# Quarter-unit conversions and later expert selections in a two-layer trunk with a top-2-of-8 expert layer

## The chip, the cores and the metric

The kernel runs on one core of a Trainium2 chip. Its time is the device time of one execution in microseconds. TensorE (PE) does the matmuls and transposes, and its weight loads (PEld in the rows) overlap them. VectorE (DVE), ScalarE (ACT) and GpSimd (POOL) work beside it, and SyncE (SP) issues most transfers from memory. The engines run their own instruction streams in the order in which these are written, and wait for each other by semaphores.

## The reference

The trunk has two layers. Each has four groups of attention heads, an output projection and a feed-forward part: dense SwiGLU in layer 0, eight experts of which each token takes two in layer 1. There are 256 tokens of width 1024, in float32.

```python
def reference(x, ...):
    for l in range(2):
        h = rms_norm(x, g_mix[l])
        qa, ka, va, qb, ..., fd = _split_cols(h @ w_in[l])
        ...                                   # four attention variants, each normed, concatenated
        x = x + jnp.concatenate(groups, axis=-1) @ w_out[l]
        h2 = rms_norm(x, g_ffn[l])
        if l % 2 == 0:
            x = x + swiglu(h2, w_ff_gate[0], w_ff_up[0], w_ff_down[0])          # 1024 -> 2816 -> 1024
        else:
            x = x + moe_swiglu(h2, w_router[0], w_exp_gate[0], w_exp_up[0], w_exp_down[0])
def moe_swiglu(h, w_router, w_gate, w_up, w_down):                          # 8 experts, 1024 -> 3584 -> 1024
    top_val, top_idx = lax.top_k(t @ w_router, 2)
    top_w = jax.nn.softmax(top_val, axis=-1)
    ...
    for e in range(8):
        y = y + gates[:, e:e + 1] * swiglu(t, w_gate[e], w_up[e], w_down[e])
```

## The kernel before, in words

A product of float32 matrices is made of three products of rounded values: each factor is split into a high part (the value rounded to PE's fast 32-bit format) and a low part (what the rounding left), and PE adds high x high, high x low and low x high. Activations are split once. Weights are streamed from memory, 2 MB at a time, into one of nine units of on-chip memory, and each such unit has to be split as it comes: `high` on ACT (L1485) copies it, rounded, into a second unit, and `low` on DVE (L2101) subtracts that copy from the original in place. Both work in `PARTS = 2` halves of 128x2048 elements. ACT raises `hi_ready` after each half, DVE waits for it and raises `lo_ready` after its own, and PE waits for `lo_ready` ahead of the first matmul that reads the half (L998, L1022, L1153, L1180, L1197).

The expert layer takes 56 steps, 7 for each of 8 experts. A step has three kinds of unit: gate, up and down (kinds 0, 1, 2), each 512 of the 3584 hidden columns. On this input every expert's tokens fit in 128 slots, so each step's matmuls run once, for 128 slots (`slots_path`). The expert with the fewest tokens fits in 64 slots: its high and low rows share one 128-wide operand, and a product takes two matmuls in place of three. Its seven steps, called small here, are spread through the others: steps 6, 13, 20, 27, 34, 41 and 48. The other 49 are big.

The order of work is written out by hand. In step m the engines do:

- PE: the gate matmuls of m (`half_up(m, 0)`, 24 matmuls of 512 columns, 16 in a small step), in seven steps the index matmuls (below), the up matmuls of m, the down matmuls of step m-1, and the transposes of the hidden values of m.
- ACT: SiLU of the gate result, `high` of gate and up for m+1, rounded hidden values of m, `high` of down for m.
- DVE: `low` of gate for m+1, the product gate x up of m (`hidden`, L2107; in a small step two folds L2313 and a product L2320), `low` of up for m+1, the low part of the hidden values (L2118), `low` of down for m, and last, where the step has one, a selection.

Seven times, for each expert after the first (n = 1 to 7), its tokens have to be fetched. DVE's `select(n)` (L2147) compares the slot numbers with a ramp and writes a one-hot table `sel`, kept in the tile osq. PE's `index(n, m)` (L1113) waits for it and multiplies the table with the token numbers. DVE casts the result to integers (`row_numbers`, L2244, tile picked), GpSimd gathers the rows with an indirect transfer, and PE transposes them in step `ROWS_AT[n]`, two steps ahead of the expert's first. Two tables place these in the stream: `INDEX_AT` is the step in which PE does the index, right behind its gate matmuls, and `SELECT_AT` the step at whose end DVE makes the selection. Worked out from the code, before the change:

| n | 1 | 2 | 3 | 4 | 5 | 6 | 7 |
|---|---|---|---|---|---|---|---|
| selection, end of DVE's step | 1 | 3 | 9 | 17 | 25 | 33 | 42 |
| index, in PE's step | 3 | 5 | 12 | 20 | 28 | 36 | 45 |
| row transposes, step | 4 | 6 | 14 | 22 | 30 | 38 | 47 |

`index_bank` chooses where in PSUM the index result goes: a bank of its own before step 6, later column 0 of the up bank of the other parity.

Of the kernel before, what the change touches and what calls it, by code (L numbers as in the profile page):

```python
# [68 lines left out]
         for g in ORDER}  # L69

FT = 512
PARTS = 2
KP = KD // PARTS


FILLS = [
# [65 lines left out]
GATHERED = [BIG[0], SMALL] + BIG[1:]  # L142
GATHER = {q: n for n, q in enumerate(GATHERED)}
ROWS_AT = {n: AT[q, 0] - 2 for n, q in enumerate(GATHERED) if n}
INDEX_AT = {n: max(m - 2, ROWS_AT.get(n - 1, 2) + 1) for n, m in ROWS_AT.items()}
SELECT_AT = {n: max(m - 3, INDEX_AT.get(n - 1, 1)) for n, m in INDEX_AT.items()}
READ_AT = {AT[q, STEPS_OF - 1] + 1: q for q in range(E - 1)}
assert [READ_AT[m] for m in sorted(READ_AT)] == list(range(E - 1))
assert all(ROWS_AT[n] < INDEX_AT[n + 1] for n in range(1, E - 1)) and SELECT_AT[1] > 0
# [42 lines left out]
def trunk(nc, x_in, g_mix, w_in, b_f, g_q, g_k, swa_sinks, rel_bias, g_out, w_out, g_ffn,  # L192
          w_ff_gate, w_ff_up, w_ff_down, w_router, w_exp_gate, w_exp_up, w_exp_down, consts, out):
    with ExitStack() as ctx:
# [273 lines left out]
        def bank(name):  # L468
            return ps[:, 6 + FILL[name] % 2, :]

        def index_bank(m):

            return ps[:, YB[1] if m < AT[SMALL, 0] else 2 * ((m + 1) % 2) + 1, 0:1]

        def pbank(m):
            return ps[:, m % 2, :]

# [35 lines left out]
            k, c = (KD, cols) if kind < 2 else (cols // P, D)  # L513
            return units_r[u][:, 0:k * c].rearrange("p (k c) -> p k c", k=k)

        def part_r(u, q, cols):
            n = KD * cols // PARTS
            return units_r[u][:, q * n:(q + 1) * n]

        def part(u, q, cols):  # L520
            n = KD * cols // PARTS
            return wmem[:, u * UNIT + q * n:u * UNIT + (q + 1) * n]

        def scale_qk(eng, l, gi, g, t):
# [167 lines left out]
        def _(pe):  # L692
# [295 lines left out]
            def gate_up(l, i, step, bufs, src, t, cols, count, kinds=(0, 1)):  # L988


                for kind in kinds:
                    full = (g_full, u_full)[kind]
                    hi, lo = weight(HIGH[l][kind], kind, cols), weight(SETS[l][i][kind], kind, cols)
                    o = ps[:, 2 * bufs + kind, 0:cols]
                    for k in range(KD):
                        if t == 0 and k % KP == 0:

                            pe.wait_ge(lo_ready[kind], step * PARTS + (k // KP + 1))  # L998
                        xhk, xlk = src[0][:, k, t * P:(t + 1) * P], src[1][:, k, t * P:(t + 1) * P]
                        pe.matmul(o, xhk, hi[:, k, :], start=(k == 0), stop=False)  # L1000
                        pe.matmul(o, xhk, lo[:, k, :], start=False, stop=False)
                        mm = pe.matmul(o, xlk, hi[:, k, :], start=False, stop=(k == KD - 1))
                    mm.then_inc(full, count)
# [8 lines left out]
            def down(l, i, step, bufs, t, cols, done, count, first=False, part_of=None):  # L1012

                hi, lo = weight(HIGH[l][2], 2, cols), weight(SETS[l][i][2], 2, cols)
                pe.wait_ge(hl_ready, done)
                blocks = cols // P
                for b in part_of or range(blocks):
                    hhb, hlb = [a[:, bufs, b * P:(b + 1) * P] for a in (hh_r, hl_r)]
                    for half in range(2):
                        part = b * PARTS // blocks + (half if blocks < PARTS else 0)  # L1020
                        if t == 0 and (half == 0 or blocks < PARTS):
                            pe.wait_ge(lo_ready[2], step * PARTS + (part + 1))  # L1022
                        o, c = ps[:, YB[t] + half, :], slice(half * 512, (half + 1) * 512)
                        pe.matmul(o, hhb, hi[:, b, c], start=(first and b == 0), stop=False, skip_group_check=True)  # L1024
                        pe.matmul(o, hhb, lo[:, b, c], start=False, stop=False, skip_group_check=True)  # L1025
                        mm = pe.matmul(o, hlb, hi[:, b, c], start=False, stop=(b == blocks - 1), skip_group_check=True)  # L1026
                if not part_of or blocks - 1 in part_of:
                    mm.then_inc(d_full, count)
# [80 lines left out]
            def index(n, m):  # L1109

                pe.wait_ge(sel_ready, n)
                for t in range(NT):
                    mm = pe.matmul(index_bank(m), sel[:, t, :], con[:, C_TOK + t:C_TOK + t + 1],  # L1113
                                   start=(t == 0), stop=(t == NT - 1))
                mm.then_inc(idx_full, 1)

# [18 lines left out]
            def half_up(m, kind):  # L1135
# [14 lines left out]
                for k in range(KD):  # L1150
                    if kind == 0 and m == 0:
                        pe.wait_ge(gx_dve, k + 1)
                    if k % KP == 0:  # L1153
                        pe.wait_ge(lo_ready[kind], (DENSE_STEPS + m) * PARTS + k // KP + 1)
                    if q == SMALL:
                        both = few_r[:, k, :]
                        pe.matmul(o, both, hi[:, k, :], start=(k == 0), stop=False)
                        mm = pe.matmul(o, both, lo[:, k, :], start=False, stop=(k == KD - 1))
                        continue
                    xhk, xlk = xeh_r[q % 2][:, k, :], xel_r[q % 2][:, k, :]  # L1160
                    pe.matmul(o, xhk, hi[:, k, :], start=(k == 0), stop=False)  # L1161
                    pe.matmul(o, xhk, lo[:, k, :], start=False, stop=False)  # L1162
                    mm = pe.matmul(o, xlk, hi[:, k, :], start=False, stop=(k == KD - 1))  # L1163
# [10 lines left out]
            def few_down(m):  # L1174
# [2 lines left out]
                hi, lo = weight(HIGH[1][2], 2, FT), weight(SETS[1][i][2], 2, FT)  # L1177
                pe.wait_ge(hl_ready, step * 2 + 2)
                for b in range(FT // P):
                    pe.wait_ge(lo_ready[2], step * PARTS + b * PARTS // 4 + 1)  # L1180
                    both = hh_r[:, i, b * P:(b + 1) * P]
                    for half in range(2):
                        o, c = ps[:, YB[1] + half, :], slice(half * 512, (half + 1) * 512)
# [4 lines left out]
            def last_down():  # L1188
# [5 lines left out]
                for half in range(2):  # L1194
                    for b in range(4):
                        if not half:
                            pe.wait_ge(lo_ready[2], step * PARTS + b * PARTS // 4 + 1)  # L1197
                        hhb, hlb = [a[:, bufs, b * P:(b + 1) * P] for a in (hh_r, hl_r)]
                        o, c = ps[:, YB[0] + half, :], slice(half * 512, (half + 1) * 512)
                        pe.matmul(o, hhb, hi[:, b, c], start=False, stop=False, skip_group_check=True)  # L1200
# [70 lines left out]
        def _(act):  # L1271
# [205 lines left out]
            def high(l, i, kind, step, use, cols=FT, first=False, last=False):  # L1477

                act.wait_ge(s_raw[i][kind], (use + 1) * 16)
                if last:  # L1480
                    act.wait_ge(g_full, step * 2 + 2)
                elif not first:
                    act.wait_ge((g_full, u_full, d_full)[kind], step * 2)
                for q in range(PARTS):
                    act.activation(part_r(HIGH[l][0 if last else kind], q, cols), part(SETS[l][i][kind], q, cols),  # L1485
                                   ACT.Copy).then_inc(hi_ready[kind], 1)

            def first_high(l, kind):
# [280 lines left out]
        def _(dve):  # L1769
# [325 lines left out]

            def low(l, i, kind, step, cols=FT, last=False):

                for q in range(PARTS):
                    dve.wait_ge(hi_ready[kind], step * PARTS + (q + 1))
                    u = SETS[l][i][kind]  # L2100
                    dve.tensor_tensor(part_r(u, q, cols), part(u, q, cols),  # L2101
                                      part_r(HIGH[l][0 if last else kind], q, cols), ALU.subtract).then_inc(lo_ready[kind], 1)

            def hidden(bufs, done, count, cols):
                dve.wait_ge(silu_ready, done)
# [135 lines left out]

            def row_numbers(n, m):
                dve.wait_ge(idx_full, n)
                dve.tensor_copy(picked[:, n:n + 1], index_bank(m)).then_inc(idx_ready, 1)  # L2244

            def places():

# [193 lines left out]
```

## Time and profile before

| what | value |
|---|---|
| median of 3 runs | 1421.23 us (1418.99 to 1421.93) |
| the profiled execution's own time | 1421.23 us |
| its span, first to last instruction | 1419.4 us |
| PE busy | 1388.3 us, 98% |
| DVE busy | 1098.6 us, 77% |
| ACT busy | 907.8 us, 64% |
| POOL busy | 98.8 us, 7% |

The span has five parts: attention of layer 0 (to some 145 us), the dense feed-forward (to some 330 us), attention of layer 1 with the router (to some 485 us), the expert layer (to 1411 us) and the last sums. The expert layer has 65% of the time.

Busy time of PE is modelled with overlapping ends, so the distances between starts tell more than durations: two 512-column matmuls start 0.226 us apart there, and a big step lasts 16.8 us. Idle time in a row stands in square brackets with the instruction that ended it. Columns of each view are given with the first group of that view.

### The profile page before, as it was taken

How to read it: one execution, taken by the hardware profiler on the slowest of the kernel's cores; microseconds unless marked ns; L12 is line 12 of the kernel's file. 1: busy time of each engine (PE TensorE's matmuls, PEld its weight loads, DVE VectorE, ACT ScalarE, POOL GpSimd, SP SyncE). 2: the span in 40 equal slices, each digit the busy share in tenths (PEclk: the TensorE clock that was granted, in tenths of full speed). 3: DMA queues.
4: the chain of work that ended last, by engine and by line, in shares of the span. 5: the costliest groups of instructions: out<-in, count | busy, mean ns of one | idle time of the engine just before them, and what ended most of it. 6: DMA issues, size and time to landing. Idle time of an engine off the chain costs nothing. (4 is left out here: it accounts for less than half of the span.)

```text
span 1419.4 us, 16127 instructions
## 1 busy us (share of the span) xinstructions
PE 1388.3 (98%) x6454; PEld 1119.9 (79%) x6454; DVE 1098.6 (77%) x926; ACT 907.8 (64%) x876; POOL 98.8 (7%) x117
## 2 busy tenths in 40 slices
PE   7999999999999999999999999999999999999998
PEld 4885888886886778888878888888878888887886
DVE  3565435543665598998999899998999999889895
ACT  4544434333544477877777787787777777678772
POOL 2040000001042100000000030000000000000110
PEclk9999999999999999999999999999999999999999
DMA  9333555527114599999999999999999999999992
GB/s 356 117 121 132 208 189 200 199 77 270 60 64 174 212 395 393 379 396 395 385 394 395 386 395 394 395 393 394 391 393 395 393 386 393 395 395 393 396 374 91
DMA packets 180674, 435.20 MB, mean 307 GB/s; under 512 B 5556, under 2 KB 10356, under 8 KB 180468
## 3 DMA queue, kind: packets, MB, share of 16 engines
q1 hardware_dynamic: 177540, 423.11, 79.5%
q0 software_dynamic: 3056, 11.02, 2.0%
q8 instruction: 53, 0.87, 0.2%
q14 instruction: 25, 0.20, 0.0%
HBM read 428.33 MB, written 5.78 MB: 306 GB/s over the span
## 5 line engine op out<-in xcount | busy, mean ns | idle before, releaser
L2101 DVE TENSOR_TENSOR unit_rounded<-wmem,unit_rounded 128x2048 fp32r<-128x2048 f32 (+1 forms) x372 | 827.6, 2267 | 101.5 <-ACT unit_rounded L1485 101.3
L1485 ACT ACTIVATE unit_rounded<-wmem 128x2048 fp32r<-128x2048 f32 (+1 forms) x372 | 686.1, 1896 | 123.3 <-PE ps L1163 59.7
L1024 PE MATMUL ps<-unit_rounded,vbuf_rounded 128*128 128x512 f32 x472 | 183.9, 390 | 0.0
L1026 PE MATMUL ps<-unit_rounded,stage_rounded 128*128 128x512 f32 x472 | 183.8, 389 | 0.0
L1025 PE MATMUL ps<-unit_rounded,vbuf_rounded 128*128 128x512 f32 x472 | 183.6, 389 | 0.0
L1161 PE MATMUL ps<-unit_rounded,hT_rounded 128*128 128x512 f32 x448 | 178.1, 398 | 0.0
L1163 PE MATMUL ps<-unit_rounded,hT_rounded 128*128 128x512 f32 x448 | 175.5, 392 | 0.0
L1162 PE MATMUL ps<-unit_rounded,hT_rounded 128*128 128x512 f32 x448 | 175.1, 391 | 0.0
L1161 PE MATMUL ps<-unit_rounded,qkT_rounded 128*128 128x512 f32 x336 | 133.4, 397 | 1.5 <-DVE qkT_rounded L2290 0.8
L1163 PE MATMUL ps<-unit_rounded,qkT_rounded 128*128 128x512 f32 x336 | 131.1, 390 | 0.0
L1162 PE MATMUL ps<-unit_rounded,qkT_rounded 128*128 128x512 f32 x336 | 130.8, 389 | 0.0
L1500 ACT ACTIVATE vbuf_rounded<-ps 128x512 fp32r<-128x512 f32 (+1 forms) x61 | 36.0, 590 | 105.1 <-PE ps L1009 105.1
L1026 PEld LDWEIGHTS ps<-unit_rounded,stage_rounded 128*128 128x128 f32 x472 | 88.6, 188 | 18.4
L1025 PEld LDWEIGHTS ps<-unit_rounded,vbuf_rounded 128*128 128x128 f32 x472 | 88.6, 188 | 18.3
L1024 PEld LDWEIGHTS ps<-unit_rounded,vbuf_rounded 128*128 128x128 f32 x472 | 88.6, 188 | 18.2
L1163 PEld LDWEIGHTS ps<-unit_rounded,hT_rounded 128*128 128x128 f32 x448 | 84.4, 188 | 18.1
L1162 PEld LDWEIGHTS ps<-unit_rounded,hT_rounded 128*128 128x128 f32 x448 | 84.7, 189 | 16.9
L1161 PEld LDWEIGHTS ps<-unit_rounded,hT_rounded 128*128 128x128 f32 x448 | 84.6, 189 | 17.0
L748 PE MATMUL ps<-wmem,hT 128*128 128x256 f32 (+2 forms) x256 | 75.0, 443 | 5.2 <-DMA wmem<-in_w_in_dram 2.5
L1161 PEld LDWEIGHTS ps<-unit_rounded,qkT_rounded 128*128 128x128 f32 x336 | 63.1, 188 | 14.7 <-DVE unit_rounded L2101 1.1
L1163 PEld LDWEIGHTS ps<-unit_rounded,qkT_rounded 128*128 128x128 f32 x336 | 63.1, 188 | 13.6
L1162 PEld LDWEIGHTS ps<-unit_rounded,qkT_rounded 128*128 128x128 f32 x336 | 63.2, 188 | 12.5
(286 smaller groups left out, 1759.7 us busy)
## 6 DMA issues: line engine op xcount, KB each, us to landing
wmem<-in_w_exp_gate_dram SPq DMA_DIRECT2D x56, 2048.0 KB, 11.4
wmem<-in_w_exp_up_dram SPq DMA_DIRECT2D x56, 2048.0 KB, 12.3
wmem<-in_w_exp_down_dram SPq DMA_DIRECT2D x56, 2048.0 KB, 12.6
wmem<-in_w_in_dram SPq DMA_DIRECT2D x4, 3072.0 KB, 17.4
wmem<-in_w_ff_up_dram SPq DMA_DIRECT2D x5, 2048.0 KB, 8.9
wmem<-in_w_ff_gate_dram SPq DMA_DIRECT2D x5, 2048.0 KB, 7.6
wmem<-in_w_ff_down_dram SPq DMA_DIRECT2D x5, 2048.0 KB, 7.6
wmem<-in_w_out_dram SPq DMA_DIRECT2D x4, 2048.0 KB, 7.7
```

The source lines that it names most:

```text
L748: mm = pe.matmul(pbank(m)[:, 0:cols], hT[:, k, t * P:(t + 1) * P], win(l, g)[:, k, c0:c0 + cols], start=(k == 0), stop=(k == KD - 1))
L1024: pe.matmul(o, hhb, hi[:, b, c], start=(first and b == 0), stop=False, skip_group_check=True)
L1025: pe.matmul(o, hhb, lo[:, b, c], start=False, stop=False, skip_group_check=True)
L1026: mm = pe.matmul(o, hlb, hi[:, b, c], start=False, stop=(b == blocks - 1), skip_group_check=True)
L1161: pe.matmul(o, xhk, hi[:, k, :], start=(k == 0), stop=False)
L1162: pe.matmul(o, xhk, lo[:, k, :], start=False, stop=False)
L1163: mm = pe.matmul(o, xlk, hi[:, k, :], start=False, stop=(k == KD - 1))
L1485: act.activation(part_r(HIGH[l][0 if last else kind], q, cols), part(SETS[l][i][kind], q, cols), ACT.Copy).then_inc(hi_ready[kind], 1)
L1500: act.activation(hh_r[:, bufs, 0:cols], ps[:, 2 * bufs, 0:cols], ACT.Copy).then_inc(hh_ready, count)
L2101: dve.tensor_tensor(part_r(u, q, cols), part(u, q, cols), part_r(HIGH[l][0 if last else kind], q, cols), ALU.subtract).then_inc(lo_ready[k ...
```

## The change

The number of parts into which `high` and `low` cut a unit goes from 2 to 4 (128x1024 elements each), PE waits for each quarter, and the index goes to column 64 of the up bank of the other parity in every step. The tables that place selections and indices have other terms.

```diff
-PARTS = 2
-KP = KD // PARTS
+QUARTERS = 4
...
-INDEX_AT = {n: max(m - 2, ROWS_AT.get(n - 1, 2) + 1) for n, m in ROWS_AT.items()}
-SELECT_AT = {n: max(m - 3, INDEX_AT.get(n - 1, 1)) for n, m in INDEX_AT.items()}
+INDEX_AT = {n: max(m - 2, ROWS_AT.get(n - 1, 0) + 1) for n, m in ROWS_AT.items()}
+SELECT_AT = {n: m - 1 for n, m in INDEX_AT.items()}
...
-        def index_bank(m):
-
-            return ps[:, YB[1] if m < AT[SMALL, 0] else 2 * ((m + 1) % 2) + 1, 0:1]
...
-                        if t == 0 and k % KP == 0:
-
-                            pe.wait_ge(lo_ready[kind], step * PARTS + (k // KP + 1))
+                        if t == 0 and k % 2 == 0:
+
+                            pe.wait_ge(lo_ready[kind], step * QUARTERS + (k // 2 + 1))
...
-                    mm = pe.matmul(index_bank(m), sel[:, t, :], con[:, C_TOK + t:C_TOK + t + 1],
+                    mm = pe.matmul(ps[:, 2 * ((m + 1) % 2) + 1, FEW:FEW + 1], sel[:, t, :], con[:, C_TOK + t:C_TOK + t + 1],
                                    start=(t == 0), stop=(t == NT - 1))
...
-                    pe.wait_ge(lo_ready[2], step * PARTS + b * PARTS // 4 + 1)
+                    pe.wait_ge(lo_ready[2], step * QUARTERS + b + 1)
...
-                for q in range(PARTS):
-                    act.activation(part_r(HIGH[l][0 if last else kind], q, cols), part(SETS[l][i][kind], q, cols),
+                for q in range(QUARTERS):
+                    act.activation(quarter_r(HIGH[l][0 if last else kind], q, cols), quarter(SETS[l][i][kind], q, cols),
                                    ACT.Copy).then_inc(hi_ready[kind], 1)
...
-                for q in range(PARTS):
-                    dve.wait_ge(hi_ready[kind], step * PARTS + (q + 1))
+                for q in range(QUARTERS):
+                    dve.wait_ge(hi_ready[kind], step * QUARTERS + (q + 1))
                     u = SETS[l][i][kind]
-                    dve.tensor_tensor(part_r(u, q, cols), part(u, q, cols),
-                                      part_r(HIGH[l][0 if last else kind], q, cols), ALU.subtract).then_inc(lo_ready[kind], 1)
+                    dve.tensor_tensor(quarter_r(u, q, cols), quarter(u, q, cols),
+                                      quarter_r(HIGH[l][0 if last else kind], q, cols), ALU.subtract).then_inc(lo_ready[kind], 1)
```

Worked out from the changed lines, the tables become:

| n | 1 | 2 | 3 | 4 | 5 | 6 | 7 |
|---|---|---|---|---|---|---|---|
| selection, end of DVE's step | 1 | 4 | 11 | 19 | 27 | 35 | 44 |
| index, in PE's step | 2 | 5 | 12 | 20 | 28 | 36 | 45 |

DVE, before, from the down unit of step 42 through the next step. Tile osq holds the selection table (here for n = 7, which takes four instructions), stage_rounded is the low part of the hidden values, obuf the product of gate and up:

```order
L2101 TENSOR_TENSOR unit_rounded<-wmem,unit_rounded 128x2048 [waits high_down_ready] x2
L2147 TENSOR_SCALAR osq<-con 128x128
L2149 TENSOR_SCALAR osq<-con 128x128
L2147 TENSOR_SCALAR osq<-con 128x128
L2149 TENSOR_SCALAR osq<-con 128x128
L2101 TENSOR_TENSOR unit_rounded<-wmem,unit_rounded 128x2048 [waits high_gate_ready] x2
L2107 TENSOR_TENSOR obuf<-ps,obuf 128x512 [waits ffn_up_done,ffn_silu_ready]
L2101 TENSOR_TENSOR unit_rounded<-wmem,unit_rounded 128x2048 [waits high_up_ready] x2
L2118 TENSOR_TENSOR stage_rounded<-ps,vbuf_rounded 128x512 [waits ffn_hidden_high_ready]
```

DVE, after the change, around the same selection, two steps further on; the product and the cast (tile picked) of step 45 are the last rows:

```order
L2113 TENSOR_TENSOR stage_rounded<-ps,vbuf_rounded 128x512 [waits ffn_hidden_high_ready]
L2096 TENSOR_TENSOR unit_rounded<-wmem,unit_rounded 128x1024 [waits high_down_ready] x4
L2142 TENSOR_SCALAR osq<-con 128x128
L2144 TENSOR_SCALAR osq<-con 128x128
L2142 TENSOR_SCALAR osq<-con 128x128
L2144 TENSOR_SCALAR osq<-con 128x128
L2096 TENSOR_TENSOR unit_rounded<-wmem,unit_rounded 128x1024 [waits high_gate_ready] x4
L2102 TENSOR_TENSOR obuf<-ps,obuf 128x512 [waits ffn_up_done,ffn_silu_ready]
L2239 CAST picked<-ps 128x1 [waits row_numbers_summed]
```

The selection stood three DVE steps ahead of the cast that answers it, and stands one ahead now; a unit is four instructions where it was two.

PE, before, between the gate and the up matmuls of step 2:

```order
L1161 MATMUL ps<-unit_rounded,qkT_rounded 128x512
L1162 MATMUL ps<-unit_rounded,qkT_rounded 128x512
L1163 MATMUL ps<-unit_rounded,qkT_rounded 128x512
L1161 MATMUL ps<-unit_rounded,qkT_rounded 128x512 [waits low_up_ready]
L1162 MATMUL ps<-unit_rounded,qkT_rounded 128x512
```

PE, after the change, at the same place (osq is the selection table); the other six indices keep their place in PE's order:

```order
L1156 MATMUL ps<-unit_rounded,qkT_rounded 128x512
L1157 MATMUL ps<-unit_rounded,qkT_rounded 128x512
L1158 MATMUL ps<-unit_rounded,qkT_rounded 128x512
L1108 MATMUL ps<-con,osq 128x1 [waits selection_ready]
L1108 MATMUL ps<-con,osq 128x1
L1156 MATMUL ps<-unit_rounded,qkT_rounded 128x512 [waits low_up_ready]
```

The first index moved from step 3 to step 2.

## Rows read from the trace of the kernel before

**Rows 1.** Windows, part of the expert layer: length, busy us (count), clock, DMA share, GB/s

```profile
600.00:800.00 200.00, 198.66 (x904) 164.03 (x903) 187.61 (x141) 152.97 (x114) 3.95 (x3) 1.00 1.04 393
```

**Rows 2.** Waits of PE's weight loads, 480 to 1420 us: total, times, longest

```profile
PEld ps L1170 <- DVE sq L2320: 5.6, 4, 2.3
PEld ps L1009 <- DVE obuf L2107: 4.6, 3, 2.5
PEld ps L1170 <- DVE obuf L2320: 3.8, 3, 1.6
...
PEld ps L1161 <- DVE unit_rounded L2101: 1.1, 1, 1.1
```

**Rows 3.** Groups by shape, DVE and ACT: busy us, mean ns, idle before

```profile
L2101 DVE TENSOR_TENSOR unit_rounded<-wmem,unit_rounded 128x1024 fp32r<-128x1024 f32 x6 | 7.1, 1222 | 6.7 <-ACT unit_rounded L1485 6.7
L1485 ACT ACTIVATE unit_rounded<-wmem 128x2048 fp32r<-128x2048 f32 x366 | 680.0, 1909 | 113.0 <-PE ps L1163 59.7 <-PE ps L1026 38.1 <-PE ps L1002 9.4
L1485 ACT ACTIVATE unit_rounded<-wmem 128x1024 fp32r<-128x1024 f32 x6 | 6.0, 1052 | 10.4 <-PE ps L1026 7.9 <-PE ps L1002 2.5
```

**Rows 4.** Timeline, a half-size unit in the dense layer: start, length, instruction

```profile
187.29 2.36 DVE L2101 TENSOR_TENSOR unit_rounded<-wmem,unit_rounded 128x1024 fp32r<-128x1024 f32 x2 [6.07 <-ACT unit_rounded L1485]
```

**Rows 5.** Timeline of PEld, where PE's gate matmuls end in the seven steps

```profile
519.42 0.19 PEld L1161 LDWEIGHTS ps<-unit_rounded,qkT_rounded 128*128 128x128 f32 x1
...
571.17 0.64 PEld L1113 LDWEIGHTS ps<-con,osq 128*128 128x128 f32 x4
...
686.01 0.64 PEld L1113 LDWEIGHTS ps<-con,osq 128*128 128x128 f32 x4
...
815.91 0.64 PEld L1113 LDWEIGHTS ps<-con,osq 128*128 128x128 f32 x4
...
945.83 0.64 PEld L1113 LDWEIGHTS ps<-con,osq 128*128 128x128 f32 x4
...
1075.71 0.64 PEld L1113 LDWEIGHTS ps<-con,osq 128*128 128x128 f32 x4
...
1223.81 0.64 PEld L1113 LDWEIGHTS ps<-con,osq 128*128 128x128 f32 x4
```

**Rows 6.** Timeline of DVE, the down unit ahead of those places, and two selections

```profile
518.54 4.48 DVE L2101 TENSOR_TENSOR unit_rounded<-wmem,unit_rounded 128x2048 fp32r<-128x2048 f32 x2
522.94 0.48 DVE L2147 TENSOR_SCALAR osq<-con 128x128 f32<-128x128 f32 x2
...
568.59 4.49 DVE L2101 TENSOR_TENSOR unit_rounded<-wmem,unit_rounded 128x2048 fp32r<-128x2048 f32 x2 [0.94 <-ACT unit_rounded L1485]
...
573.00 0.86 DVE L2290 SCALAR_TENSOR_TENSOR con_rounded<-ps,gT,con_rounded 128x64 fp32r<-128x64 f32 x4
...
683.46 4.49 DVE L2101 TENSOR_TENSOR unit_rounded<-wmem,unit_rounded 128x2048 fp32r<-128x2048 f32 x2 [1.04 <-ACT unit_rounded L1485]
...
815.16 4.49 DVE L2101 TENSOR_TENSOR unit_rounded<-wmem,unit_rounded 128x2048 fp32r<-128x2048 f32 x2 [1.04 <-ACT unit_rounded L1485]
...
944.69 4.47 DVE L2101 TENSOR_TENSOR unit_rounded<-wmem,unit_rounded 128x2048 fp32r<-128x2048 f32 x2
...
1073.98 4.47 DVE L2101 TENSOR_TENSOR unit_rounded<-wmem,unit_rounded 128x2048 fp32r<-128x2048 f32 x2
...
1221.26 4.49 DVE L2101 TENSOR_TENSOR unit_rounded<-wmem,unit_rounded 128x2048 fp32r<-128x2048 f32 x2 [1.04 <-ACT unit_rounded L1485]
```

**Rows 7.** Timeline of PEld, the two longest waits in the expert layer

```profile
1285.14 0.32 PEld L1170 LDWEIGHTS ps<-con,sq 64*128 64x128 f32 x4 [2.32 <-DVE sq L2320]
...
1402.34 0.42 PEld L1009 LDWEIGHTS ps<-con,obuf 128*128 128x128 f32 x4 [2.46 <-DVE obuf L2107]
```

**Rows 8.** Windows behind the first of those waits

```profile
1286.00:1289.40 3.40, 3.40 (x10) 2.62 (x9) 3.40 (x2) 3.40 (x3) 0.00 (x0) 0.50 1.06 394
1289.40:1293.00 3.60, 3.60 (x17) 2.94 (x17) 3.60 (x5) 0.29 (x2) 0.57 (x1) 1.00 1.02 406
```

**Rows 9.** Timeline of ACT, the last unit

```profile
1395.24 3.72 ACT L1485 ACTIVATE unit_rounded<-wmem 128x2048 fp32r<-128x2048 f32 x2 [2.40 <-DMA wmem<-in_w_exp_down_dram]
```

More of the change, by code:

```diff
@@ L514, in weight, with quarter_r, quarter @@
             return units_r[u][:, 0:k * c].rearrange("p (k c) -> p k c", k=k)
-        def part_r(u, q, cols):
-            n = KD * cols // PARTS
+        def quarter_r(u, q, cols):
+            n = KD * cols // QUARTERS
             return units_r[u][:, q * n:(q + 1) * n]
-        def part(u, q, cols):
-            n = KD * cols // PARTS
+        def quarter(u, q, cols):
+            n = KD * cols // QUARTERS
             return wmem[:, u * UNIT + q * n:u * UNIT + (q + 1) * n]
@@ L1019, in down @@
                     for half in range(2):
-                        part = b * PARTS // blocks + (half if blocks < PARTS else 0)
-                        if t == 0 and (half == 0 or blocks < PARTS):
-                            pe.wait_ge(lo_ready[2], step * PARTS + (part + 1))
+                        part = b * QUARTERS // blocks + (half if blocks < QUARTERS else 0)
+                        if t == 0 and (half == 0 or blocks < QUARTERS):
+                            pe.wait_ge(lo_ready[2], step * QUARTERS + (part + 1))
                         o, c = ps[:, YB[t] + half, :], slice(half * 512, (half + 1) * 512)
@@ L1152, in half_up @@
                         pe.wait_ge(gx_dve, k + 1)
-                    if k % KP == 0:
-                        pe.wait_ge(lo_ready[kind], (DENSE_STEPS + m) * PARTS + k // KP + 1)
+                    if k % 2 == 0:
+                        pe.wait_ge(lo_ready[kind], (DENSE_STEPS + m) * QUARTERS + k // 2 + 1)
                     if q == SMALL:
@@ L1196, in last_down @@
                         if not half:
-                            pe.wait_ge(lo_ready[2], step * PARTS + b * PARTS // 4 + 1)
+                            pe.wait_ge(lo_ready[2], step * QUARTERS + b + 1)
                         hhb, hlb = [a[:, bufs, b * P:(b + 1) * P] for a in (hh_r, hl_r)]
@@ L2243, in row_numbers @@
                 dve.wait_ge(idx_full, n)
-                dve.tensor_copy(picked[:, n:n + 1], index_bank(m)).then_inc(idx_ready, 1)
+                dve.tensor_copy(picked[:, n:n + 1], ps[:, 2 * ((m + 1) % 2) + 1, FEW:FEW + 1]).then_inc(idx_ready, 1)
             def places():
```

## The prediction

> **What bounds the kernel now.** I read the windows first. In 200 us of the expert layer PE is busy for 198.7, DVE for 187.6 and ACT for 153.0, at PE's full clock [rows 1]. Memory delivers 393 GB/s there, which looks like a second bound; but ACT, the first to touch a loaded unit, waited 113 us ahead of its 366 conversions of 2048 columns, and 107 of these were for PE, which had to free the rounded copy [rows 3]. So the transfers keep up, and PE sets the pace. Next I read for what PE itself waits. It is little: 5.6 and 3.8 us in the seven small steps, where PE needs the folded product from DVE, 4.6 us in three waits for a product in big steps or at the end, and 1.1 us at the start for the first split unit [rows 2]. Any new wait of PE in this layer is therefore paid in full, and all that finer splitting could give back is a part of these 15.1 us.
>
> **Part 1: four pieces in place of two.** The first piece of a unit on ACT takes 1.05 us where it took 1.91 [rows 3], so where DVE had waited for ACT it starts 0.86 us earlier. Call this g. On DVE a pair of 1024-column pieces takes 2.36 us and one takes 1.22, so the next starts 1.14 after the last [rows 3, 4]. Four make 3 x 1.14 + 1.22 = 4.64 us against 4.49 for two halves [rows 6], so each unit costs DVE 0.15 us more; call it u. In 200 us there are some 12.6 steps (16.8 us for a big one, less for a small one) with three units each: 38 u = 5.7 us, and DVE's 187.6 becomes 193.3 of 200. It stays below PE. ACT pays at most 4 x 1.05 - 3.72 = 0.49 per unit [rows 3, 9], 19 us in the 200, and has 47 idle. So neither becomes the bound on average; what counts is the places where PE waits.
>
> The Trainium skill speaks against small pieces ("VectorE: DVE Perf Modes", section on the TRN2 errata): source reads from on-chip memory pay a fixed latency in each instruction, and many small tiles pay it many times. Its formula for a float32 tensor_tensor, (N + 151)/0.96 ns, agrees with the single durations here (1222 ns) but would, if nothing overlapped, make u 0.31 us. By the Trainium skill's number, an estimate, the sum below would be 5 to 6 us higher. The trace has 1.14 us from start to start and not 1.22, so I keep 0.15.
>
> In a small step DVE waits for ACT ahead of the down unit, then works without a break through two units to the folded product. PE's wait there becomes 0.86 - 2 x 0.15 = 0.56 shorter. At the end of the kernel the last unit comes from memory at 1395.24 [rows 9]; DVE can start g earlier, has finished other work just then, and needs u more: gain 0.65. At the start PE's 1.1 us go, and the product behind it comes earlier: 1.3 us, counted with the first place below.
>
> **Part 2: the selections.** This is the large term. Before, DVE had made each selection two or three steps ahead (n = 1: two) and PE never waited for it: no row of the waits has the index line [rows 2]. After the change six of seven stand at the end of DVE's step m-1, and PE wants them right behind the gate matmuls of m; for n = 1 the selection stays in step 1 and the index moves up to step 2, to the same effect. DVE ends its step m-1 only when it has converted the down unit of m-1, which PE needs a whole up phase later. Behind the waiting index on PE stand the up matmuls of m, the down matmuls of m-1 and everything else; SP's next loads and ACT's next conversions wait for those in turn, so nothing catches up.
>
> For each place: the end of the down unit on DVE [rows 6], plus 0.41 for the selection (0.48 in a row of two instructions, less overlap; 0.96 for n = 7, which has four), minus g if DVE had waited for ACT since its last break, plus u for each unit since, against the time when PE is there [rows 5].
>
> - n = 1, step 2: the first two waits for ACT in this layer both shorten. DVE's chain ends 0.9 earlier than 523.42, at 522.5; PE's up matmuls stood at 519.42. With hand-over and 0.6 for the index itself, which no longer stands in step 3, +3.1 in all. PE arrives 1.3 earlier than before, so it idles 4.4.
> - n = 2, step 5: 573.08 - 0.86 + 0.15 + 0.86 (the gathered rows of n = 1, which come ahead of the selection) + 0.41 = 573.64 against 571.17: +2.5.
> - n = 3, step 12: 687.95 - 0.71 + 0.41 = 687.65 against 686.01: idle 1.6. In the small step that follows PE had waited 1.6 for a DVE held up by the seventeen small instructions of `places`; that wait takes most of it back. Net +0.3.
> - n = 4, step 20, itself small, so PE is there early: 819.65 - 0.71 + 0.41 = 819.35 against 815.91: idle 3.4, of which the step's later wait gives back 0.6: +2.8.
> - n = 5, step 28, behind a small step: DVE has worked without a break for four units: 949.16 - 0.86 + 0.60 + 0.41 = 949.3 against 945.83: +3.5. PE arrives 0.56 earlier, so it idles 4.0.
> - n = 6, step 36: seven units since the break. The old selection of step 33 falls out of this chain: 1078.45 - 0.86 + 1.05 - 0.41 + 0.41 = 1078.6 against 1075.71: +2.9, idle 3.9.
> - n = 7, step 45: 1225.75 - 0.71 + 0.96 = 1226.0 against 1223.81: +2.2.
>
> Together +17.3 us. Against it stand the small steps not yet counted, of steps 41 and 48 (0.56 each), of step 6 (0.1, as a wait for a product follows that keeps the rest), and the end (0.65): -1.9. So the mechanism without the clock gives +15.4.
>
> **Part 3: PE's clock.** PE sat idle for 2.32 us at 1285, and from 1286.0 to 1289.4 the clock was 0.50 of full, the level of 1.2 GHz; 3.4 us at half pace lose 1.7 us of work [rows 7, 8]. After the 2.46 us at 1402 it stayed at 2.4 GHz, and none of the waits of 1.6 us or less was followed by a drop. The new waits are 4.4, 4.0, 3.9 and 3.4 us, longer than any of these, and 2.5 and 2.2, like the two that went either way. Bounds: 0, if none drops the clock, and six times 1.7, 10.2 us, if all do. I take a drop for each of the four long ones and nothing for the others, and take off the one at 1285, whose wait shrinks to 1.8: 3 x 1.7 = +5.1.
>
> The Trainium skill ("TensorE: Matmul & The Clock Gate", section "HAM oscillation — how this bites in real kernels") says that waits ahead of matmuls can return the clock to half each time they occur. A sum by that for all six waits over 2 us would be 3.4 us higher than mine; the trace's 2.46 us wait shows that it need not happen.
>
> **Left out, and what hides it.** PE gets more semaphore waits within a unit (four for two). In the old trace the waits of PE's weight loads name a split unit only once, for the 1.1 us at the start [rows 2]; elsewhere DVE is ahead, and further waits that are already met cost nothing that shows. If it costs 0.01 us each, 300 of them are 3 us. The index result's new column and bank change no count of instructions. The gathers: index n = 1 comes a step earlier; all others keep their step, and PE reads the rows two steps later (for n = 2, one). GpSimd's part follows the later casts, but so does PE. In the dense layer DVE is ahead too. In the attention parts one gate and one up unit are split among the softmax work: ACT at most 0.5 us later for each, DVE 0.15. I count nothing for it; if no slack covers it, it is 2 us over two layers, and a gain of g is possible on the other side.
>
> **The sum.** The profiled execution took 1421.23 us, which is the median of the runs: 1421.2 + 15.4 + 5.1 = 1441.7, so 1442 us, 1.4% slower.
>
> **Rivals.**
> - No clock drop (0.2): the waits are short enough for the granted clock, as the one at 1402 was. 1421.2 + 15.4 = 1436.6.
> - More clock (0.13): all six waits over 2 us drop it, and one lasts longer or the drop falls into a part where DVE then waits on PE and the next selection comes later too: 1421.2 + 15.4 + 6 x 1.7 = 1447, to 1450.
> - Serial pieces (0.05): u is 0.31 us, each chain above grows by its units: 1447 without more clock.
> - Absorbed (0.04): a wait at the index only moves PE's slack. DVE and the transfers run ahead during it and PE's other waits vanish. Against it: there are only 15 us of those, and half lie at places without a selection before them. Then +5: 1426.
> - Faster (0.03): the first quarter reaches DVE so early that the selection is made before PE has done its gate matmuls. It would take a selection 1.6 to 4.4 us earlier at the seven places, and g is 0.86; if DVE's pieces ran ahead by that much, only the gains would be left, 7 x 0.56 + 1.3 + 0.65 = 5.9: 1415. It decides at the point where the down unit of m-1 ends before PE's gate phase of m. Nothing in [rows 5, 6] is on its side.
> - The change of pieces does nothing, since DVE waits for the same copy: that would take g from the sums at five places, some 4 us: within the range.
>
> **How the numbers follow.** The main case has 0.55, and its own range is 1439 to 1445. With the cases on both sides I give 1433 to 1449. Faster or slower means by over 0.2%, about what a measurement of this kernel can tell: faster 0.03, same 0.03, slower 0.94.
>
> **What the changed profile would show.** Seven waits of PE's weight loads at the index line for DVE's selection, none under 1.5 us and the longest at steps 2, 28 and 36, 22 us in total with a longest of some 4.4. Clock windows of 0.50 behind most of the long ones. In the small steps PE's waits for DVE's folded product shorter, near 5 us in total from 9.4. DVE's conversions of 1024 columns at 1.14 us from start to start. The big steps still 16.8 us. I would be wrong if the index line waits for nothing, if PE starts to wait for split units (`lo_ready`) in big steps, which would mean that DVE's 193 of 200 was too near the bound, or if ACT begins to wait for transfers.

## The result and the profile after

The changed kernel takes 1444.14 us (median of 4 runs, 1441.36 to 1444.46), against 1420.11 for the kernel before (1418.95 to 1421.93): a ratio of 1.0164, 95% interval 1.0145 to 1.0182. It is slower by 24 us, where 20.8 had been predicted. Its profiled execution took 1443.86 us, with a span of 1442.1.

The page after, busy time (its lines are numbered five lower than before: L2096 is `low`, L1480 `high`, L1108 the index, L2142 and L2144 the selection):

```profile
PE 1398.3 (97%) x6454; PEld 1125.0 (78%) x6454; DVE 1123.9 (78%) x1298; ACT 941.5 (65%) x1248; POOL 102.4 (7%) x117
```

PE has the same matmuls and is busy 10 us longer. Hold that: the same work at full clock cannot take 10 us more, and the clock rows below account for it.

After, the waits of PE's weight loads from 480 to 1445 us (total, times, longest), against [rows 2]:

```profile
PEld ps L1108 <- DVE osq L2142: 20.0, 6, 4.4
PEld ps L1004 <- DVE obuf L2102: 4.3, 4, 1.7
PEld ps L1165 <- DVE sq L2315: 2.9, 3, 1.8
PEld ps L1108 <- DVE osq L2144: 2.2, 1, 2.2
PEld ps L1165 <- DVE obuf L2315: 1.7, 3, 0.6
```

The index line, absent before, now has seven waits and 22.2 us. The small steps went from 5.6 + 3.8 to 2.9 + 1.7 us, and the 1.1 us for the first split unit are gone. The same seven waits in the timeline of PEld after (start, length, instruction, in brackets the idle time ahead and what ended it), where [rows 5] had no idle time:

```profile
520.62 0.52 PEld L1108 LDWEIGHTS ps<-con,osq 128*128 128x128 f32 x4 [4.36 <-DVE osq L2142]
576.26 0.72 PEld L1108 LDWEIGHTS ps<-con,osq 128*128 128x128 f32 x4 [2.45 <-DVE osq L2142]
694.07 0.52 PEld L1108 LDWEIGHTS ps<-con,osq 128*128 128x128 f32 x4 [1.70 <-DVE osq L2142]
826.32 0.93 PEld L1108 LDWEIGHTS ps<-con,osq 128*128 128x128 f32 x4 [3.52 <-DVE osq L2142]
962.18 0.92 PEld L1108 LDWEIGHTS ps<-con,osq 128*128 128x128 f32 x4 [4.09 <-DVE osq L2142]
1098.02 0.52 PEld L1108 LDWEIGHTS ps<-con,osq 128*128 128x128 f32 x4 [3.92 <-DVE osq L2142]
1249.20 0.52 PEld L1108 LDWEIGHTS ps<-con,osq 128*128 128x128 f32 x4 [2.22 <-DVE osq L2144]
```

After, the timeline of DVE at the fifth of them (n = 5, step 27):

```profile
952.24 4.62 DVE L2096 TENSOR_TENSOR unit_rounded<-wmem,unit_rounded 128x1024 fp32r<-128x1024 f32 x4
956.78 0.41 DVE L2320 TENSOR_TENSOR vbuf_rounded<-ps,vbuf_rounded 128x256 fp32r<-128x256 f32 x1
957.12 4.61 DVE L2096 TENSOR_TENSOR unit_rounded<-wmem,unit_rounded 128x1024 fp32r<-128x1024 f32 x4
961.66 0.47 DVE L2142 TENSOR_SCALAR osq<-con 128x128 f32<-128x128 f32 x2
```

DVE never idles here. It holds the down unit from 957.12 to 961.73, a unit that PE needs a phase later, and the 0.47 us of selection stand behind it; PE had ended its gate matmuls at 958.1. That is the whole loss in one place: a short instruction that is wanted now, queued behind 4.6 us that are not.

After, windows (length, busy us and count of PE, PEld, DVE, ACT and POOL, then granted clock, DMA share, GB/s): the plain stretch of [rows 1], the five stretches behind index waits in which the clock fell, and the one behind the last:

```profile
600.00:800.00 200.00, 197.87 (x903) 162.90 (x903) 192.64 (x214) 160.52 (x192) 2.88 (x3) 1.00 1.03 391
521.50:525.50 4.00, 4.00 (x12) 3.12 (x11) 3.61 (x4) 0.00 (x0) 0.00 (x0) 0.57 1.05 389
576.50:580.00 3.50, 3.50 (x11) 2.89 (x11) 3.50 (x4) 2.21 (x3) 0.00 (x0) 0.51 1.05 407
825.50:832.50 7.00, 6.18 (x17) 5.03 (x18) 5.89 (x8) 3.47 (x5) 0.00 (x0) 0.51 0.98 376
962.00:969.50 7.50, 7.32 (x20) 5.98 (x21) 4.67 (x5) 0.99 (x2) 0.00 (x0) 0.54 0.82 304
1098.50:1102.50 4.00, 4.00 (x13) 3.14 (x13) 4.00 (x4) 0.50 (x1) 0.00 (x0) 0.57 1.03 393
1249.00:1253.00 4.00, 3.80 (x19) 3.19 (x20) 4.00 (x5) 2.89 (x4) 0.00 (x0) 1.00 1.01 401
```

Where the clock fell, to 0.50 or the 1.2 GHz level, PE starts 12 or 13 matmuls in 4 us, and 19 in the last row. Followed window by window, the clock was low for 3.4, 3.4, 6.8, 6.8 and 3.4 us, and PE had work in all but some 0.7 us of these: 23.1 us at half pace, 11.5 us lost, against 1.7 in the expert layer before [rows 8].

How the lost time builds up is read from the first transpose of the hidden values in each step, after minus before (worked out from the two timelines of PE; negative is earlier):

| step | 1 | 2 | 4 | 5 | 7 | 12 | 13 | 20 | 27 | 28 | 34 | 36 | 41 | 45 | 55 |
|---|---|---|---|---|---|---|---|---|---|---|---|---|---|---|---|
| us | -3.1 | 3.2 | 2.7 | 6.6 | 6.4 | 7.9 | 6.9 | 12.9 | 12.3 | 19.4 | 18.4 | 23.8 | 23.2 | 25.3 | 22.5 |

It jumps at the seven index steps 2, 5, 12, 20, 28, 36 and 45 (together +32.2) and falls by 0.5 to 1.0 in most of the small ones, by 1.5 behind step 48, where the kernel before had its lowered clock, and by 0.8 at the end. The kernel with the quarters alone (below) has most of these falls too. Of what the late selections lost, some 0.9 us come back at step 13 and 0.4 at step 34, and little more: hardly anything catches up.

### The profile page after: what moved, and what is told of

Read it like the earlier page. It is cut to its first block and busy times, and to the rows that moved or that the text cites. A ratio compares the mean times of both kernels' runs of the same rounds, so it can differ in the third digit from the quotient of the medians.

```text
span 1442.1 us, 16873 instructions
## 1 busy us (share of the span) xinstructions
PE 1398.3 (97%) x6454; PEld 1125.0 (78%) x6454; DVE 1123.9 (78%) x1298; ACT 941.5 (65%) x1248; POOL 102.4 (7%) x117
## 5 line engine op out<-in xcount | busy, mean ns | idle before, releaser
L2096 DVE TENSOR_TENSOR unit_rounded<-wmem,unit_rounded 128x1024 fp32r<-128x1024 f32 (+1 forms) x744 | 853.0, 1209 | 60.0 <-ACT unit_rounded L1480 59.3
L1480 ACT ACTIVATE unit_rounded<-wmem 128x1024 fp32r<-128x1024 f32 (+1 forms) x744 | 720.4, 1045 | 139.1 <-PE ps L1158 77.4
L1156 PE MATMUL ps<-unit_rounded,qkT_rounded 128*128 128x512 f32 x336 | 135.1, 402 | 0.8 <-DVE qkT_rounded L2285 0.8
L1157 PE MATMUL ps<-unit_rounded,qkT_rounded 128*128 128x512 f32 x336 | 132.8, 395 | 0.0
L1158 PE MATMUL ps<-unit_rounded,qkT_rounded 128*128 128x512 f32 x336 | 132.7, 395 | 0.0
L1156 PEld LDWEIGHTS ps<-unit_rounded,qkT_rounded 128*128 128x128 f32 x336 | 64.3, 191 | 14.0 <-DVE qkT_rounded L2285 1.0
L1158 PEld LDWEIGHTS ps<-unit_rounded,qkT_rounded 128*128 128x128 f32 x336 | 64.2, 191 | 13.9
L1157 PEld LDWEIGHTS ps<-unit_rounded,qkT_rounded 128*128 128x128 f32 x336 | 64.3, 191 | 12.9
## 6 DMA issues: line engine op xcount, KB each, us to landing
wmem<-in_w_exp_gate_dram SPq DMA_DIRECT2D x56, 2048.0 KB, 10.9
wmem<-in_w_exp_down_dram SPq DMA_DIRECT2D x56, 2048.0 KB, 10.9
```

What stands on the lines that cost most here:

```text
L1480: act.activation(quarter_r(HIGH[l][0 if last else kind], q, cols), quarter(SETS[l][i][kind], q, cols), ACT.Copy).then_inc(hi_ready[kind], 1)
L2096: dve.tensor_tensor(quarter_r(u, q, cols), quarter(u, q, cols), quarter_r(HIGH[l][0 if last else kind], q, cols), ALU.subtract).then_inc(l ...
```

## The experiments

Two things had to be told apart, the finer pieces and the late selections, and within the second the wait itself from the clock that falls behind it. Each kernel was timed beside the kernel before on the same chip: the first, the second, the one with n = 5 late and the filled waits on one where the kernel before had 1420.3 us, the other three on one where it had 1419.7. The index's new place in PSUM goes with the late selections in two of them and was not timed alone. Little is left for it to explain: at steps 12 and 45, where the clock stayed up, the changed kernel falls behind by 1.5 and 2.05 us, less than its waits of 1.70 and 2.22.

### The quarters alone

```diff
-PARTS = 2
+PARTS = 4
```

The tables of the kernel before stay. The theory gives a small gain here and the whole loss to the selections; the rival is that four waits and four pieces per unit cost time.

> Four pieces for each unit, with the tables and the index bank of the kernel before. My theory (late selections cost the time, pieces give a little back): no wait of PE at the index line; PE's steps stand earlier by 2.8 us at the first transposes of the expert layer and by some 0.56 at five of the small steps, the half clock at 1286 us goes, the end gives 0.8. Sum about -8 us, 1412 us (1409 to 1415). Rival one (the extra instructions cost time on DVE and ACT): 1424 or more. Rival two (pieces do nothing): 1420.

Measured: 1413.56 us (1412.84 to 1413.96, 5 runs), ratio 0.995, 0.9937 to 0.9964. The quarters alone gain 6.6 us. The waits of PE's weight loads, 480 to 1420 us, in this kernel (lines as before):

```profile
PEld ps L1009 <- DVE obuf L2107: 4.7, 4, 2.1
PEld ps L1170 <- DVE sq L2320: 3.7, 4, 1.8
PEld ps L1170 <- DVE obuf L2320: 2.5, 3, 1.4
```

No row has the index line. The small steps wait 6.2 us where they waited 9.4 [rows 2], and no window in the layer shows a lowered clock: that at 1286 [rows 8] is gone as well. No cost of four semaphore waits per unit shows.

A part of the 6.6 us is that clock, and it was not there in every execution of the kernel before: in 15 of the 29 beside these experiments its mean granted clock was 1.000, which leaves no room for a lowered stretch of 3.4 us, with medians of 1419.0 us on the one chip and 1419.1 on the other. Against those on the same chip the quarters gain 5.4 us. The 8 us of the expectation were worked out from the profiled execution, which had lowered stretches; between the two profiled executions the step is 1421.2 - 1413.7 = 7.5 us.

### The late selections alone

```diff
-INDEX_AT = {n: max(m - 2, ROWS_AT.get(n - 1, 2) + 1) for n, m in ROWS_AT.items()}
-SELECT_AT = {n: max(m - 3, INDEX_AT.get(n - 1, 1)) for n, m in INDEX_AT.items()}
+INDEX_AT = {n: max(m - 2, ROWS_AT.get(n - 1, 0) + 1) for n, m in ROWS_AT.items()}
+SELECT_AT = {n: m - 1 for n, m in INDEX_AT.items()}
```

With the index bank of the change, and units in halves as before.

> Two pieces for each unit as before, with the changed tables and the changed index bank. My theory: seven waits at the index line, each up to 0.7 us longer than with four pieces where DVE had waited for ACT (2.45, 1.70, 3.52, 2.21 become some 3.2, 2.4, 4.2, 2.9), the rest much as they were (4.1 to 4.4); nothing given back at the start, the small steps or the end. 1444 + 8 = 1452 us (1448 to 1457). Rival (the time comes from the pieces): 1420 to 1426.

Measured: 1456.1 us (1454.42 to 1457.08, 4 runs), ratio 1.0253, 1.0237 to 1.027. The waits of PE's weight loads in this kernel, 480 to 1455 us:

```profile
PEld ps L1113 <- DVE osq L2147: 21.0, 6, 4.2
PEld ps L1170 <- DVE sq L2320: 4.6, 3, 2.3
...
PEld ps L1113 <- DVE osq L2149: 2.9, 1, 2.9
```

23.9 us of index waits instead of 22.2, and in the expert layer seven lowered stretches of the clock instead of five: six behind index waits (all but that of n = 3, 2.42 us) and one behind the 2.32 us at step 48. Where DVE had waited for ACT the four waits are 3.17, 2.42, 4.21 and 2.93 us, as expected; at n = 6 it is 3.23, less than the 4.1 to 4.4 expected. So the selections alone cost 36 us; on top of the quarters they cost 1444.1 - 1413.6 = 30.6. The change holds a small gain and a large loss, and the quarters make the loss a little smaller.

### One late selection, and the last one

```diff
+SELECT_AT[5] = INDEX_AT[5] - 1
```

and, in a kernel of its own, `SELECT_AT[7] = INDEX_AT[7] - 1`; both on top of the quarters alone.

> As the first kernel (four pieces, old tables), with the selection for n = 5 alone at the end of step 27. My theory: one wait of 4.1 us at the index of step 28, and a half clock behind it for 3.4 to 6.8 us, which loses 1.7 to 3.4 us: 5.8 to 7.5 us over the first kernel, all of it between the transposes of steps 27 and 28. Rival (a later wait gives it back): under 3 us over the first kernel.

> As the first kernel (four pieces, old tables), with the selection for n = 7 alone at the end of step 44. The changed kernel idled 2.2 us there and kept the full clock. My theory: 2.1 to 2.3 us over the first kernel where the clock stays, 1.7 more if it drops: 1415.7 to 1417.5. Rival (a wait of this length costs nothing behind it): 1413.6.

Measured: 1420.15 us for n = 5 (1418.6 to 1421.58, 10 runs; ratio 0.9998, 0.9989 to 1.0007) and 1417.47 us for n = 7 (1415.79 to 1417.97, 10 runs; ratio 0.9981, 0.9971 to 0.9991). Against the quarters alone that is +6.6 and +3.9 us. In the kernel with n = 5 late, the wait and the window behind it:

```profile
PEld ps L1114 <- DVE osq L2148: 4.1, 1, 4.1
943.50:950.50 7.00, 5.59 (x15) 4.62 (x16) 5.90 (x7) 2.23 (x3) 0.00 (x0) 0.51 1.03 396
```

and in the kernel with n = 7 late:

```profile
PEld ps L1114 <- DVE osq L2150: 2.2, 1, 2.2
1222.00:1226.00 4.00, 4.00 (x12) 3.08 (x12) 3.53 (x4) 1.70 (x2) 0.00 (x0) 0.57 1.03 405
```

One selection of two instructions, 0.47 us of DVE's time, costs 6.6 us of the kernel by its place in DVE's order: 4.1 of wait, and some 2.8 (half of the 5.6 us that PE worked in the lowered stretch). Between the transposes of steps 27 and 28 this kernel falls behind the quarters alone by 6.5 us, near that sum (6.9) and the difference of the medians. For n = 7 the wait is 2.2 us, as in the changed kernel, but here the clock fell behind it and there it did not. Nor need it fall in every execution: the mean granted clock of the ten runs from 0.998 (five of them) to 1.000 (two). The two kernels compared for n = 7 ran on different chips; against the kernel with selections two steps ahead (below), timed beside it, the step is 3.5 us.

### Work in the waits

```diff
+                for _ in range({1: 15, 2: 8, 3: 5, 4: 12, 5: 14, 6: 13, 7: 7}[n]):
+                    pe.matmul(ps[:, 5 if n <= 2 else 2 * ((m + 1) % 2) + 1, P:2 * P], ident, ident, start=True, stop=True)
```

On top of the whole change: PE does matmuls of 128 columns, whose result nobody reads, ahead of each index. The selections stay late; only the idle time is filled.

> The changed kernel with 5 to 15 small matmuls of the identity, written to an unused part of PSUM, ahead of each index, to fill 1.2 to 3.6 us of each wait. If the half clock behind the waits costs a share of its own, it goes: the windows of 0.50 vanish, each wait plus filler lasts as long as before, and the time falls by the 10 to 11 us of work lost at half clock, to 1433 us (1431 to 1437). Rival (the waits alone are the price and the clock is hidden by them): 1444, or a little more where filler overruns.

Measured: 1432.32 us (1431.95 to 1434.83, 4 runs), ratio 1.0088, 1.007 to 1.0106. The index waits that are left, and two windows of this kernel that hold the places of n = 1, 2, 4 and 5:

```profile
PEld ps L1110 <- DVE osq L2144: 3.6, 6, 0.8
PEld ps L1110 <- DVE osq L2146: 0.4, 1, 0.4
500.00:600.00 100.00, 98.25 (x475) 81.33 (x474) 90.15 (x97) 76.79 (x93) 2.07 (x2) 1.00 0.99 369
800.00:1000.00 200.00, 198.94 (x935) 165.07 (x934) 185.95 (x187) 155.73 (x181) 6.65 (x3) 1.00 1.03 387
```

The clock stays at 2.4 GHz and 11.8 us come back, though PE waits just as long for the same selections. Against this kernel the changed one falls behind at exactly the places where its clock fell: by 1.6 us each at steps 2, 5 and 36, 2.9 at step 20 and 3.2 at step 28, and by nothing at steps 12 and 45 (first transposes again). This is the part of the loss that is the clock. The 11.5 us worked out from the lowered windows of the changed kernel agree with it. So from the kernel before to the changed one: quarters -6.6, late selections at full clock +18.8, clock +11.8, together +24.0.

### Two steps ahead

```diff
-SELECT_AT = {n: max(m - 3, INDEX_AT.get(n - 1, 1)) for n, m in INDEX_AT.items()}
+SELECT_AT = {n: max(m - 2, INDEX_AT.get(n - 1, 1)) for n, m in INDEX_AT.items()}
```

On top of the quarters alone: the selections are moved as well, but by one step less than the change moves them.

> Four pieces, with each selection two steps ahead of its index (three before, one in the changed kernel; n = 1 and 2 as before). My theory: a selection at the end of DVE's step m-2 is ready a whole step before PE asks for it, so nothing is lost: 1413.6, within 2 us. Rival (the distance matters by degrees, as DVE lags behind the small steps): some places wait, 1415 to 1422.

Measured: 1413.98 us (1413.27 to 1415.65, 5 runs), ratio 0.996, 0.9946 to 0.9974: the same as the quarters alone. No wait at the index line. At two steps ahead, one DVE step of about 16.8 us earlier than in the change, all of the late selections' 30 us are gone. Being one step later than in the old tables costs nothing; the loss is all in the last step.

### Eight parts

```diff
-PARTS = 2
+PARTS = 8
```

With the waits of the down matmuls adapted. If finer is better, eight would gain again; DVE's time per unit speaks against it.

> As the first kernel (old tables and bank), with eight pieces of 512 columns for each unit. My theory: the first piece on ACT is some 0.4 us shorter still, but each unit costs DVE some 0.4 us over two halves where four pieces cost 0.15. In 200 us of the expert layer DVE would need 187.6 + 38 x 0.4 = 203 us, so DVE becomes the bound there or close to it, and PE waits for split units in and behind small steps: slower than with four pieces, 1418 to 1435. Rival (finer is better still, or the same, since PE and not DVE bounds the layer): 1409 to 1414.

Measured: 1427.91 us (1425.64 to 1430.47, 4 runs), ratio 1.0057, 1.0038 to 1.0077. Windows, the group of `low` by shape (busy, mean ns, idle before) and the first waits of PE's weight loads in this kernel:

```profile
600.00:800.00 200.00, 196.47 (x888) 161.96 (x887) 198.65 (x357) 169.49 (x328) 6.56 (x3) 0.99 1.03 388
1000.00:1200.00 200.00, 198.41 (x901) 163.24 (x901) 198.35 (x342) 175.11 (x337) 6.52 (x3) 1.00 1.04 393
L2101 DVE TENSOR_TENSOR unit_rounded<-wmem,unit_rounded 128x512 fp32r<-128x512 f32 x1464 | 893.2, 678 | 25.3 <-ACT unit_rounded L1485 25.2
PEld ps L1009 <- DVE obuf L2107: 9.5, 6, 3.4
PEld ps L1170 <- DVE sq L2320: 4.8, 4, 2.4
PEld ps L1170 <- DVE obuf L2320: 4.2, 3, 2.5
```

DVE is at 198.5 of 200 us and has become a bound; yet, against the expectation, PE waits for no split unit. It waits for the products gate x up, which stand behind eight pieces in DVE's order and come late (9.5 us where the quarters had 4.7). With the small steps and 0.6 us more for a product in another tile that is 19.1 us of waits against 10.9. Behind three of them, of 2.5, 2.4 and 3.4 us, the clock fell for 3.4 us, which loses another 5.1. Together 13.3 us, where the two profiles lie 12.9 apart. DVE, nearly full, shows here at its most urgent instruction, not at its most frequent one. Of two, four and eight parts, four is the best cut here.

## Why the prediction came out as it did

**The bound and the place were right.** PE sets the pace and every new wait is paid. The forecast had seven waits at the index line, none under 1.5 us, 22 us together, the longest 4.4 at steps 2, 28 and 36; the trace has 1.7 to 4.36 us, 22.2 together, and 4.36, 4.09 and 3.92 at these three. Working out each place by itself from rows of the old trace is a method to reuse.

| n | 1 | 2 | 3 | 4 | 5 | 6 | 7 |
|---|---|---|---|---|---|---|---|
| idle forecast | 4.4 | 2.5 | 1.6 | 3.4 | 4.0 | 3.9 | 2.2 |
| idle measured | 4.4 | 2.45 | 1.7 | 3.5 | 4.1 | 3.9 | 2.2 |

**u was right.** DVE went to 192.64 of 200 us (forecast 193.3). The means by shape after:

```profile
L2096 DVE TENSOR_TENSOR unit_rounded<-wmem,unit_rounded 128x1024 fp32r<-128x1024 f32 x732 | 845.5, 1217 | 54.4 <-ACT unit_rounded L1480 53.7
L1480 ACT ACTIVATE unit_rounded<-wmem 128x1024 fp32r<-128x1024 f32 x732 | 713.8, 1052 | 128.9 <-PE ps L1158 77.4 <-PE ps L1021 38.1 <-PE ps L997 8.1
```

Single pieces take 1.22 and 1.05 us, but four in a row 4.62 (the timeline above), so u is 4.62 - 4.49 = 0.13 us. Serial pieces would be 4 x 1.217 = 4.87 us: in a row each piece starts 1.13 us after the last, 0.08 us before a piece of 1.217 us would be over. The Trainium skill ("VectorE: DVE Perf Modes", the TRN2 errata) has many small tiles pay the fixed latency each time; its formula for one instruction agrees with the 1217 ns of one piece, and the 4.62 us row shows that a good part of that latency lies under the next piece. The rival of serial pieces falls. ACT took 7.6 us more in 200 (160.52 - 152.97), well under the 19 that were its bound, and its idle time is still nearly all for PE (123.6 of 128.9 us in the row).

**The small steps were right.** Forecast near 5 us of waits, 4.6 measured, and the wait at step 48 went from 2.32 to 1.83 us without a drop of the clock.

**The clock was mis-sized.** The step of the prediction that failed is the term for the clock: four drops of 1.7 us, less the one at 1285, +5.1. Measured were 11.5 less 1.7, +9.8. Two assumptions were off. The price of one drop came from a single stretch of 3.4 us [rows 8]; two of the five lasted 6.8, which is 3.0 us of the miss. And of the two waits that could go either way, the 2.45 us at n = 2 did drop it, another 1.7. The upper bound that the prediction gave for the new waits, six times 1.7 or 10.2 us, lies below the 11.5 measured: it had allowed for more drops, but not for longer ones. The Trainium skill ("TensorE: Matmul & The Clock Gate", section "HAM oscillation — how this bites in real kernels") tells of a clock that returns to half at each wait of a burst pattern, and the prediction had priced that as a drop for all six waits over 2 us. Five of the six dropped it, so that count was nearer than the four forecast.

The reading that no wait of 1.6 us or less was followed by a drop holds for the expert layer, and not for the whole trace. In the router part, at 477.0, the old clock fell as well, where PE had waited no longer than 1.10 us for another engine but did small matmuls with gaps between them (the changed kernel has the same waits there and kept the clock):

```profile
477.00:480.60 3.60, 3.60 (x20) 3.60 (x19) 1.84 (x12) 0.00 (x0) 0.00 (x0) 0.53 0.99 324
```

**The start was mis-sized the other way.** At step 1 of the layer the changed kernel is 3.1 us early. The forecast counted 1.3 us there, from the first wait for a split unit and the product behind it, and nothing for what lies ahead. Two parts were missed:

- From the first matmul of the dense part to the first of the router it takes 0.67 us less (324.52 against 325.19), because the dense part's one wait of PE's weight loads for a product fell from 1.8 to 1.1 us. The six other kernels with more than two parts have 324.3 to 324.5, and the kernel with the late selections and halves 325.1 and a wait of 1.8. So the finer pieces made this gain; the prediction had only "In the dense layer DVE is ahead too" and counted nothing.
- The router part is 0.95 us shorter. There PE does 14 matmuls of its own to bridge a wait. The group of these, before and then after (busy, mean ns):

```profile
L1080 PE MATMUL ps<-con 128*128 128x128 f32 x14 | 3.2, 403 | 0.0
```

```profile
L1075 PE MATMUL ps<-con 128*128 128x128 f32 x14 | 2.0, 281 | 0.0
```

They ran at half clock, for the most part, in both profiled kernels with two parts and at full clock in all seven with four or eight. That this comes from the parts was not tested; each count is one execution of each kernel. The parts cannot be all of it: the kernel before has two parts, and a mean clock of 1.000 in 15 executions leaves no room for this stretch either.

Beyond that the start is not a fixed quantity. The attention of layer 0, which comes first, ends up to 1.5 us earlier or 1.2 us later in the other profiles than in the one before; between the two profiles compared here it differs by 0.1.

**The sum.** In the trace, without the lowered stretches of the expert layer: 22.5 - 9.8 = 12.7 us, against 15.4 forecast. Of these 2.7 us, 1.8 are the start, and 0.95 of that is itself clock; the rest is spread over the places, none off by more than 0.4. With the clock 22.5 against 20.5. By medians of the runs the step is 24.0. Terms that were 2.7 too high and 4.7 too low met near the measured time, inside the range of 1433 to 1449. The sign and the size of the late selections (17.3 us forecast with the start's 1.3 in them, 18.8 measured between two kernels that both have the quarters) rest on shown causes. That the total came within 2 us is luck in part: two errors of opposite sign.

**The rivals.** No clock drop (1436.6) falls: there were five. "More clock" (1447 to 1450) was near in mechanism, with five drops where it had six and two of them longer; its time was too high mostly because the start was cheaper. Serial pieces fall by the 4.62 us row. Absorbed (1426) and faster (1415) fall by the seven waits. The edit of pieces does something: 6.6 us.

## What to carry to other kernels

Leave at least one full step between a short instruction on an in-order engine and the place where another engine waits for it. Here a selection at the end of the step two before its use cost nothing, and one at the end of the step just before, behind 4.6 us of work wanted later, cost 30 us of 1414 over seven places. When two edits are bundled, time each alone, since the good half (quarters, 0.5% faster) can be hidden by the other, as here. When a change adds idle time to a busy PE, price the wait and then the clock behind it apart, and give the clock a wide range; if the wait cannot be removed, try matmuls whose result nobody reads: here they kept the clock up and gave back 11.8 us.

## What the hardware showed that was not expected

- A lowered stretch of the clock behind a wait in the expert layer lasted either 3.4 or 6.8 us, in all of these profiles. It doesn't go with the length of the wait, as the changed kernel shows; it goes with the moment at which the clock fell, seen from the end of PE's wait (read from windows of 0.05 us):

| wait, us | wait over at | clock fell at | low for, us |
|---|---|---|---|
| 4.36 | 520.6 | 521.9 | 3.4 |
| 2.45 | 576.3 | 576.5 | 3.4 |
| 3.52 | 826.3 | 825.7 | 6.8 |
| 4.09 | 962.2 | 962.2 | 6.8 |
| 3.92 | 1098.0 | 1098.75 | 3.4 |

  Over all profiles there are 18 such stretches. In the six of 6.8 us the clock fell while PE still waited or within 0.04 us of its return; in the twelve of 3.4 us it fell 0.25 us or more after. The rows of the two long ones above:

```profile
825.70:832.50 6.80, 6.18 (x17) 5.03 (x18) 5.69 (x8) 3.27 (x4) 0.00 (x0) 0.50 0.99 376
962.20:969.00 6.80, 6.80 (x18) 5.54 (x19) 4.47 (x4) 0.79 (x1) 0.00 (x0) 0.50 0.87 323
```

  So a drop costs 1.7 us or up to twice that, and the filled waits bear this out (1.6 or 2.9 to 3.2 us a place). What sets the moment was not tested.
- Between 2.2 and 2.5 us a wait goes either way. 2.22 us at n = 7 left the clock at 1.00 in the changed kernel, and a 2.2 us wait at the same place dropped it with n = 7 late alone; 2.32 dropped it before, and 2.46 didn't [rows 7, 8]; 2.42 didn't with the late selections alone. What decides it stays open.
- Back to back, each further piece on DVE cost some 0.07 us beyond its share of the elements: 4.62 us for four of 1024 columns against 4.49 for two of 2048.
